# The second part's last turn: all projections ahead of the last output products; the tables' exponentials beside the Toeplitz evictions from turn 13 on

## The chip, the cores and the metric

One Trainium2 chip, all 8 of its cores, one program. Each core takes half of one batch element (4096 of 8192 tokens) with a halo. The time is that of the slowest core, in microseconds of the device.

## What is computed

One layer of a hybrid encoder: a bidirectional state space model (32 groups of 16 channels, 64 complex states) beside a 2-D neighbourhood attention with a learned position bias, then an output projection and a gated per-layer embedding. Cut to what matters here:

```
hn = rms_norm(h, norm_pre);  u_s, z_s, q, k, v, z_n = split(hn @ w_in)
y_s = s5_bidirectional(u_s, ...)          # scan in both directions, then gelu, glu, * silu(z_s)
scores = q . k * scale + bias(rpb)        # 8 x 16 window, clamped at the borders
y_n = softmax(scores) v * silu(z_n)
h = h + rms_norm(concat(y_s, y_n) @ w_out, norm_post)
h = h + sigmoid(h @ w_ple_gate) * rms_norm(p @ w_ple, ple_norm)
```

The bias enters as a factor: exp(scores + bias) = exp(scores) * exp(bias). exp(bias) is a table for each of four head pairs (128 x 3584, bf16), loaded as bias and turned into its exponential on the chip.

## The kernel before

The program has four parts that follow each other on every engine: `block_u` (projections u and z, matrices of the state space model), `block_m` (projections k, v, q, z_n interleaved with the state space model), `block_a` (attention) and `block_t` (output projection and the rest). The change lies in `block_m`; the spans of the trace that matter are some 540 to 690 us for it and 690 us on for `block_a`.

`block_m` runs 17 turns, k = 0 to 16. In each turn all engines go through the same list:

- Eight projections, `unit(8 * k)` to `unit(8 * k + 7)`, of 8 matmuls of 128x512 each (`L962`, `L964`). Even turns have four of q and four of z_n (named n), odd turns four of k and four of v. ScalarE evicts k and q by Copy and takes the Tanh of n; VectorE evicts v and finishes n. Three banks go round for them: projection n reuses the bank of n - 3.
- For turns 0 to 15, the state space model of group pair k: four B products, four C products, the states Z, four Toeplitz products T (`L1049`, `L1050`). ScalarE evicts B (`L909`), C (`L918`) and T (`L930`); B, C and T go through two banks in turn, so that a product waits for the eviction of the one two before it. VectorE also reads T, for lag zero (`lag0`, `L1203`), after ScalarE has evicted the bank, and then runs `twist`, `scan`, `untwist`. SP then sends the states to ST by four DMAs (`L757`).
- For turns 1 to 16, two output products of group pair k - 1 (`outputs`, from `L1000` on), which need ST; both use bank 2, evicted by ScalarE into ysb (`L941`). Their order in a turn: g2 = 0, then projection 8k + 7, then g2 = 1.

`table(k + 1)` on ScalarE, between the C and the T loop, makes the rotation table of the next turn with two Sin and a Square (`L860` to `L863`); from k = 15 on it does nothing. VectorE makes the next turn's matrices and angles, and every second turn normalises x for the coming projections (`normed`, even turns up to 14).

The four exponential tables of the attention overlay the buffers of x. POOL requests them at k = 11, 13, 15 and 17 (`L846`), each when projection 8k - 1, the last of turn k - 1, is complete; so the fourth waits for projection 135, the last of all. `bias(piece)` on ScalarE (`L895`) takes the exponential of a quarter of a table in place, pieces 0 to 11 for the first three tables. The fourth table's four pieces stand in `block_a`, one ahead of each of the score exponentials 8 to 11 (`L1418`). In `block_a` ScalarE takes exp of the scores (`L1427`), VectorE multiplies by the table (`L1514`), PE multiplies by V.

When turn 15's last T product and output product are complete, SP requests the first q, k and v for the attention ahead of the states' DMA of turn 15.

Of the kernel before, what the change touches and what calls it, by code (L numbers as in the profile page):

```python
# [614 lines left out]
def unit_of(n):  # L615

    if n < 8:
        return ("k", "v")[n // 4], -1, n % 4
    i, m = (n - 8) // 16, (n - 8) % 16
    return "kvqn"[m // 4], i, m % 4  # L620


def block_m(c, P, U):
# [5 lines left out]
    with ExitStack() as st:  # L629
# [90 lines left out]
        def halves(i):  # L720
            return ((i, slice(0, 4), slice(4, 8)), (i + 1, slice(4, 8), slice(0, 4)))
# [127 lines left out]
        def act_prog(q):  # L849
            U.act(q)  # L850
            e = c.act.on(q)

            def table(k):
                if k >= 16:
                    return
                e.wait_ge(s_y, k + 1)
                e.wait_ge(s_rt, k)
                if k >= 2:
                    e.wait_ge(s_post, k - 1)
                q.activation(out=rt[k % 2][:, 1, :], in_=ya[:], func=AF.Sin, scale=TWO_PI * (1.0 - 1e-6)).then_inc(s_sin, 1)  # L860
                q.activation(out=yb[:], in_=ya[:], func=AF.Sin, scale=PI).then_inc(s_sin, 1)
                e.wait_ge(s_sin, 3 * k + 2)
                q.activation(out=yb[:], in_=yb[:], func=AF.Square).then_inc(s_sin, 1)  # L863

            def unit(n):
                nm, i, idx = unit_of(n)
                k = ("p", n)
                if nm == "v":
                    return
                B.wait_full(e, k)  # L870
                if nm == "k":
                    if i >= 0:
                        d_k.wait(e, i)
                    B.emptied(k, q.activation(out=Ks[:, idx, :], in_=B.f32(k), func=AF.Copy))
                elif nm == "q":
                    src = B.f32(k).rearrange("p (c r j) -> p c r j", c=8, r=8)
                    e.wait_ge(s_one, 11)
                    for m, (t, a, b) in enumerate(halves(i)):
                        if t >= 2:
                            d_q[t % 2].wait(e, t // 2 - 1)  # L880
                        dst = Qg[t % 2][:, idx, :].rearrange("p (c r j) -> p c r j", c=8, r=8)
                        ins = q.activation(out=dst[:, :, b, :], in_=src[:, :, a, :], func=AF.Copy)
                        if m:
                            B.emptied(k, ins)
                else:
                    m = n // 16 * 4 + idx
                    e.wait_ge(s_qn, 4 * i + idx - 1)
                    q.activation(out=tz[idx % 2][:], in_=B.f32(k), func=AF.Tanh, scale=0.5).then_inc(s_tz, 1)

            def bias(piece):  # L890
                hp, at = piece // 4, piece % 4
                if at == 0:
                    P.d_tab[hp].wait(e, 0)
                t = xb[(21 + hp) % NX][:].rearrange("p a b -> p (a b)")[:, 896 * at:896 * at + 896]
                q.activation(out=t, in_=t, func=AF.Exp).then_inc(P.s_tab, 1)  # L895

            table(0)
            B.wait_read(e, ("z", 15, 1))
            for k in range(17):
                unit(8 * k)  # L900
                for dg in range(4):
                    if k >= 15:
                        bias(8 * (k - 15) + dg)
                    if k < 16:
                        kk = ("B", k, dg)
                        B.wait_full(e, kk)
                        if k >= 1:
                            B.wait_full(e, ("Z", k - 1))
                        B.emptied(kk, q.activation(out=Bs[:, dg].rearrange("p a b -> p (a b)"), in_=B.f32(kk), func=AF.Copy))  # L909
                    if dg % 2:  # L910
                        unit(8 * k + 1 + dg // 2)
                for dg in range(4):
                    if k == 15:
                        bias(4 + dg)
                    if k < 16:
                        kk = ("C", k, dg)
                        B.wait_full(e, kk)
                        B.emptied(kk, q.activation(out=Cs[k % 3][:, dg, 1:5, :].rearrange("p a b -> p (a b)"), in_=B.f32(kk),  # L918
                                                   func=AF.Copy))
                    if dg % 2:  # L920
                        unit(8 * k + 3 + dg // 2)
                table(k + 1)
                for dg in range(4):
                    if k < 16:
                        kk = ("T", k, dg)
                        B.wait_full(e, kk)
                        if k >= 2:
                            B.wait_full(e, ("y", k - 2, 1))
                        d = dg // 2
                        B.emptied(kk, q.activation(out=Ts[k % 2][:, dg % 2, 1 + 3 * d:4 + 3 * d, :].rearrange("p a b -> p (a b)"),  # L930
                                                   in_=B.f32(kk)[:, 128:512], func=AF.Copy))
                    if dg % 2:
                        unit(8 * k + 5 + dg // 2)
                for g2 in range(2):
                    if k >= 1:
                        kk = ("y", k - 1, g2)
                        b = (2 * (k - 1) + g2) % 4
                        B.wait_full(e, kk)
                        if k >= 3:
                            d_y[b].wait(e, (k - 1) // 2 - 1)  # L940
                        B.emptied(kk, q.activation(out=ysb[b][:], in_=B.f32(kk), func=AF.Copy))  # L941
                    if g2 == 0:
                        unit(8 * k + 7)

        def pe_prog(q):
# [68 lines left out]
            for k in range(17):  # L1014
                unit(8 * k)
                if k == 0:
                    e.wait_ge(s_one, 8)
                    B.wait_read(e, ("z", 15, 0))
                    B.wait_read(e, ("z", 15, 1))
                M, m, C = MM[k % 2], mt[k % 2], Cs[k % 3]  # L1020
                for dg in range(4):
                    if k < 16:
                        kk = ("B", k, dg)
                        e.wait_ge(s_mm, 4 * k + dg + 1)
                        d_mt[k % 2].wait(e, k // 2)
                        B.wait_empty(e, kk)
                        B.filled(kk, q.matmul(B.f32(kk), lhsT=m[:, 1, dg, :], rhs=M[:, dg, 1:5, :].rearrange("p a b -> p (a b)"),
                                              start=True, stop=True))
                    if dg % 2:
                        unit(8 * k + 1 + dg // 2)  # L1030
                for dg in range(4):
                    if k < 16:
                        kk = ("C", k, dg)
                        d_C[k % 3].wait(e, 2 * (k // 3) + 1)
                        B.wait_empty(e, kk)
                        for col, sl in ((0, 3), (1, 2), (2, 1), (3, 0)):
                            ins = q.matmul(B.f32(kk)[:, 128 * col:128 * col + 128], lhsT=M[:, dg, sl, :], rhs=C[:, dg, 0, :],
                                           start=True, stop=True)
                        B.filled(kk, ins)
                    if dg % 2:  # L1040
                        unit(8 * k + 3 + dg // 2)
                if k < 16:
                    states(k)
                for dg in range(4):
                    if k < 16:
                        kk = ("T", k, dg)
                        B.wait_read(e, ("C", k, dg))
                        B.wait_empty(e, kk)
                        q.matmul(B.f32(kk)[:, 0:128], lhsT=m[:, 0, dg, :], rhs=C[:, dg, 4, :], start=True, stop=True)  # L1049
                        B.filled(kk, q.matmul(B.f32(kk)[:, 128:512], lhsT=m[:, 0, dg, :],  # L1050
                                              rhs=C[:, dg, 0:3, :].rearrange("p a b -> p (a b)"), start=True, stop=True))
                    if dg % 2:
                        unit(8 * k + 5 + dg // 2)
                for g2 in range(2):
                    if k >= 1:
                        outputs(k - 1, g2)
                    if g2 == 0:
                        unit(8 * k + 7)

        def dve_prog(q):  # L1060
# [935 lines left out]
```

## Time and profile before

| | us |
|---|---|
| median of 3 runs | 1173.74 (1172.33 to 1199.09) |
| profiled execution | 1167.09 |
| its span, slowest core (7) | 1165.5 |
| spans of the eight cores | 1148.9 to 1165.5 |
| PE busy | 999.0 (86%) |
| VectorE busy | 869.2 (75%) |
| ScalarE busy | 638.8 (55%) |
| POOL busy | 178.3 (15%) |

The span goes from the first to the last instruction of the slowest core. Busy shares are means over four parts with different limits, so what one turn is worth has to be read in that turn. "Releaser" is what ended an engine's idle time before an instruction. PE, DVE, ACT, POOL and SP are TensorE, VectorE, ScalarE, GpSimd and SyncE.

### The profile page before, as it was taken

The page shows a single profiled execution, that of the slowest core. Times are in us where ns is not written, and L with a number is a line of the kernel's source. Part 1 is how long each engine was busy: PE and PEld are TensorE (multiplying, and loading weights), DVE is VectorE, ACT ScalarE, POOL GpSimd, SP SyncE. Part 2 cuts the span into 40 slices and gives each one's busy share as a digit, 9 for nine tenths or more (in the row PEclk, how much of TensorE's full clock was granted, in tenths as well). Part 3 has the DMA queues.
Part 4 walks back from the last instruction along what each step waited for, and adds up shares of the span by engine and source line. Part 5 has one row for each costly group of instructions (what it writes and reads, how often), then busy time and mean ns, then how long its engine had stood idle before and what let it go on. Part 6 is the DMA issues. An engine that isn't in the chain of part 4 may idle for free.

```text
span 1165.5 us, 21238 instructions; the slowest of 8 cores (1148.9 to 1165.5 us)
## 1 busy us (share of the span) xinstructions
PE 999.0 (86%) x6480; PEld 494.8 (42%) x6480; DVE 869.2 (75%) x1360; ACT 638.8 (55%) x1020; POOL 178.3 (15%) x236
## 2 busy tenths in 40 slices
PE   4788968998699889898998877777758999999995
PEld 1333423444355555454554434434423444444442
DVE  0387948995787887878878536878856999999973
ACT  2425523333355454455444659999956666666552
POOL 2000000021000000000000000000001555555554
PEclk8989989998899999999989987989969999999998
DMA  9978996897633444344442395967474777777653
GB/s 139 210 141 163 179 208 120 211 188 172 133 109 102 134 158 125 96 115 126 145 137 92 84 297 200 230 187 204 86 192 95 172 181 178 166 184 177 146 163 109
DMA packets 119774, 182.22 MB, mean 156 GB/s; under 512 B 51952, under 2 KB 88816, under 8 KB 115696
## 3 DMA queue, kind: packets, MB, share of 16 engines
q1 hardware_dynamic: 111088, 136.43, 39.6%
q0 software_dynamic: 8576, 44.44, 23.8%
q8 instruction: 55, 0.90, 0.3%
q14 instruction: 55, 0.45, 0.1%
HBM read 153.69 MB, written 61.08 MB: 184 GB/s over the span
## 4 chain that ended last, share of the span: by engine, by line
PE 38%; DVE 30%; DMA 11%; issue 11%; ACT 6%; SPq 1%; DVEq 1%; POOL 1%; POOLq 0%; ACTq 0%
PE ps L1736 10%; PE ps L1769 9%; PE ps L964 4%; PE ps L1484 4%; PE ps L1453 3%; DMA u_d<-sb_ust 3%; DMA sb_cst<-cst 3%; DVE sb_R L1171 2%; DVE sb_tt L1157 2%; PE ps L1748 2%; ACT sb_E L1427 2%; PE ps L1759 2%; DVE sb_ust L442 2%; DVE sb_MM L1120 2%; DVE sb_m L418 2%
## 5 line engine op out<-in xcount | busy, mean ns | idle before, releaser
L407 PE MATMUL ps<-sb_x,sb_wu 128*128 128x512 bf16 x480 | 113.2, 396 | 19.1 <-DVE sb_ust L442 15.3
L1769 PE MATMUL ps<-sb_wgate,sb_h1T 128*128 128x512 bf16 x512 | 115.7, 379 | 4.4 <-ACT sb_sg L1711 4.4
L1427 ACT ACTIVATE sb_E<-ps 128x1024 bf16<-128x1024 f32 (+5 forms) x144 | 107.6, 810 | 4.5 <-PE ps L1453 4.3
L1514 DVE TENSOR_TENSOR sb_E<-sb_E,sb_x 128x1024 bf16<-128x1024 bf16 (+3 forms) x128 | 71.3, 592 | 38.1 <-ACT sb_E L1427 37.6
L1453 PE MATMUL ps<-sb_Qb,sb_Kb 64*128 64x256 bf16 (+3 forms) x544 | 52.6, 267 | 39.1 <-ACT sb_E L1427 35.4
L1663 POOL TENSOR_TENSOR sb_et<-sb_et,sb_h 128x1024 f32<-128x1024 f32 x32 | 75.4, 2356 | 63.3 <-DVE sb_h L1799 57.1
L1484 PE MATMUL ps<-sb_E,sb_Vb 128*64 128x256 bf16 (+4 forms) x1088 | 81.6, 270 | 2.3 <-issue 0.9
L407 PEld LDWEIGHTS ps<-sb_x,sb_wu 128*128 128x128 bf16 x480 | 48.3, 101 | 82.8 <-issue 31.9
L1769 PEld LDWEIGHTS ps<-sb_wgate,sb_h1T 128*128 128x128 bf16 x512 | 49.9, 98 | 65.3 <-issue 5.4
L1706 ACT ACTIVATE sb_h1b<-sb_h 128x1024 bf16<-128x1024 f32 x32 | 33.8, 1057 | 79.5 <-DVE sb_h L1799 79.5
L1736 PE MATMUL ps<-sb_wout,sb_mixn 128*128 128x512 bf16 x256 | 67.9, 389 | 9.2 <-DVE sb_h L1795 4.8
L964 PE MATMUL ps<-sb_x,sb_wk 128*128 128x512 bf16 x288 | 69.3, 384 | 4.1 <-DVE sb_Vs L1084 2.6
L962 PE MATMUL ps<-sb_wv,sb_x 128*128 128x512 bf16 x288 | 69.6, 386 | 0.0
L1736 PE MATMUL ps<-sb_wout,sb_x 128*128 128x512 bf16 x256 | 67.5, 387 | 0.0
L964 PE MATMUL ps<-sb_x,sb_wn 128*128 128x512 bf16 x256 | 66.8, 410 | 0.0
L407 PE MATMUL ps<-sb_x,sb_wz 128*128 128x512 bf16 x256 | 58.7, 386 | 7.5 <-DVE sb_ust L442 7.5
L1484 PEld LDWEIGHTS ps<-sb_E,sb_Vb 128*64 128x64 bf16 x1088 | 48.8, 117 | 29.8 <-issue 28.0
L964 PE MATMUL ps<-sb_x,sb_wq 128*128 128x512 bf16 x256 | 60.1, 379 | 1.0 <-DVE sb_Vs L1084 1.0
L364 ACT ACTIVATE sb_sq<-sb_x 128x2048 bf16<-128x2048 bf16 x32 | 59.2, 1897 | 0.0
L1811 DVE SCALAR_TENSOR_TENSOR sb_x<-sb_tzs,sb_x 128x512 bf16<-128x512 bf16 x32 | 53.4, 1670 | 5.7 <-ACT sb_tzs L1691 5.7
L1795 DVE SCALAR_TENSOR_TENSOR sb_h<-ps,sb_rr,sb_npost 128x1024 f32<-128x1024 f32 x32 | 41.0, 1280 | 21.8 <-POOL sb_rr L1658 21.8
L930 ACT ACTIVATE sb_Ts<-ps 128x384 bf16<-128x384 f32 x64 | 28.9, 485 | 49.5 <-PE ps L1050 49.5
(201 smaller groups left out, 2027.1 us busy)
## 6 DMA issues: line engine op xcount, KB each, us to landing
sb_xo<-xo SPq DMA_DIRECT2D x32, 512.0 KB, 5.5
out<-sb_et SPq DMA_DIRECT2D x32, 512.0 KB, 5.7
sb_x<-xs POOLq DMA_DIRECT2D x15, 1024.0 KB, 12.9
sb_x<-xn POOLq DMA_DIRECT2D x9, 1024.0 KB, 12.1
u_d<-sb_ust SPq DMA_DIRECT2D x128, 64.0 KB, 8.5
sb_Ub<-u_d SPq DMA_DIRECT2D x32, 256.0 KB, 4.0
v_d<-sb_Vs SPq DMA_DIRECT2D x9, 768.0 KB, 6.0
sb_Vb<-v_d SPq DMA_DIRECT2D x9, 768.0 KB, 6.2
```

The costliest lines, as they stand in the source:

```text
L364: q.activation(out=sq[s % 2][:, 4 * h:4 * h + 4, :], in_=xb[s % NX][:, 4 * h:4 * h + 4, :], func=AF.Square).then_inc(s_sq, 1)
L407: ins = q.matmul(B.pair(k)[:, (ct % 2) * 512:(ct % 2) * 512 + 512], lhsT=w[:, kt, ct * 128:(ct + 1) * 128], rhs=x[:, kt, :], start=(kt == ...
L962: ins = q.matmul(B.f32(k), lhsT=x[:, kt, cs], rhs=wv[:, kt, :], start=(kt == 0), stop=(kt == 7))
L964: ins = q.matmul(B.f32(k), lhsT=W[nm][:, kt, cs], rhs=x[:, kt, :], start=(kt == 0), stop=(kt == 7))
L1427: B.emptied(k, q.activation(out=E[n % NE][:, 0:2 * m].rearrange("p (h m) -> p h m", h=2), in_=B.pair(k).rearrange("p (h m) -> p h m", h=2) ...
L1453: ins = q.matmul(B.pair(k)[:, 512 * h + kb * nq:512 * h + kb * nq + nq], lhsT=Kb[(i + kb) % 3][rows, hp, 128 * s:128 * s + 128], rhs=rhs, ...
L1484: ins = q.matmul(ps[rows, o0:o0 + c7], lhsT=lhsT, rhs=E[n % NE][:, x0:x0 + c7], start=(n % 4 == 0 and kb == 0), stop=(n % 4 == 3 and kb == ...
L1514: q.tensor_tensor(out=ev, in0=ev, in1=tv, op=ALU.mult).then_inc(s_prob, 1)
L1663: q.tensor_tensor(out=et[u % NO][:], in0=et[u % NO][:], in1=h1[u % NH][:], op=ALU.add).then_inc(s["fin"], 1)
L1736: ins = q.matmul(B.pair(k)[:, 512 * h:512 * h + 512], lhsT=lhsT, rhs=X.wout[:, (kt + 4) % 8, 512 * h:512 * h + 512], start=(kt == 0), stop ...
L1769: ins = q.matmul(B.pair(k)[:, 512 * h:512 * h + 512], lhsT=h1T[t % 2][:, kt, :], rhs=X.wgate[:, kt, 512 * h:512 * h + 512], start=(kt == 0 ...
L1811: q.scalar_tensor_tensor(out=z, in0=tz[n % 2][:], scalar=1.0, in1=z, op0=ALU.add, op1=ALU.mult).then_inc(s["yz"], 1)
```

## The change

Two things in `block_m`, in ScalarE's and PE's programs, and with the same instructions as before:

- The exponentials of pieces 0 to 7 move. Before, pieces 0 to 3 stood one ahead of each B eviction of turn 15 and 4 to 7 ahead of each C eviction. After, pieces 0 and 1 stand ahead of the first and third T eviction of turn 13, 2 and 3 likewise in turn 14, and 4 to 7 ahead of the four T evictions of turn 15. Pieces 8 to 11 stay in turn 16, where there are no B products.
- In turn 16 projection 135 moves ahead of both output products, on PE and on ScalarE. VectorE, SP and POOL keep their programs.

```diff
--- before.py
+++ after.py
@@ -899,8 +899,8 @@
             for k in range(17):
                 unit(8 * k)
                 for dg in range(4):
-                    if k >= 15:
-                        bias(8 * (k - 15) + dg)
+                    if k == 16:
+                        bias(8 + dg)
                     if k < 16:
                         kk = ("B", k, dg)
                         B.wait_full(e, kk)
@@ -910,8 +910,6 @@
                     if dg % 2:
                         unit(8 * k + 1 + dg // 2)
                 for dg in range(4):
-                    if k == 15:
-                        bias(4 + dg)
                     if k < 16:
                         kk = ("C", k, dg)
                         B.wait_full(e, kk)
@@ -921,6 +919,10 @@
                         unit(8 * k + 3 + dg // 2)
                 table(k + 1)
                 for dg in range(4):
+                    if k in (13, 14) and dg % 2 == 0:
+                        bias(2 * (k - 13) + dg // 2)
+                    if k == 15:
+                        bias(4 + dg)
                     if k < 16:
                         kk = ("T", k, dg)
                         B.wait_full(e, kk)
@@ -931,6 +933,8 @@
                                                    in_=B.f32(kk)[:, 128:512], func=AF.Copy))
                     if dg % 2:
                         unit(8 * k + 5 + dg // 2)
+                if k == 16:
+                    unit(8 * k + 7)
                 for g2 in range(2):
                     if k >= 1:
                         kk = ("y", k - 1, g2)
@@ -939,7 +943,7 @@
                         if k >= 3:
                             d_y[b].wait(e, (k - 1) // 2 - 1)
                         B.emptied(kk, q.activation(out=ysb[b][:], in_=B.f32(kk), func=AF.Copy))
-                    if g2 == 0:
+                    if g2 == 0 and k < 16:
                         unit(8 * k + 7)
 
         def pe_prog(q):
@@ -1051,10 +1055,12 @@
                                               rhs=C[:, dg, 0:3, :].rearrange("p a b -> p (a b)"), start=True, stop=True))
                     if dg % 2:
                         unit(8 * k + 5 + dg // 2)
+                if k == 16:
+                    unit(8 * k + 7)
                 for g2 in range(2):
                     if k >= 1:
                         outputs(k - 1, g2)
-                    if g2 == 0:
+                    if g2 == 0 and k < 16:
                         unit(8 * k + 7)
 
         def dve_prog(q):
```

## Rows read from the trace of the kernel before

**Rows 1.** Spans and mean granted clock by core.

```profile
core 3: 1162.7 us, clock 0.951
...
core 7: 1165.5 us, clock 0.943
```

**Rows 2.** Busy time by stretch, core 7, turns 13 and 15; header names columns.

```profile
core 7: us, PE busy (x) PEld busy (x) DVE busy (x) ACT busy (x) POOL busy (x), PEclk, DMA share, GB/s
592.70:614.60 21.90, 21.90 (x159) 12.71 (x157) 15.93 (x37) 10.70 (x21) 0.00 (x0) 1.00 0.57 152
641.80:668.30 26.50, 22.45 (x157) 12.60 (x155) 12.73 (x29) 16.99 (x27) 0.00 (x0) 1.00 0.34 90
```

**Rows 3.** Timeline, PE, turns 13, 15: start, us, engine, line, operation, count, [idle].

```profile
592.78 1.89 PE L964 MATMUL ps<-sb_x,sb_wk 128*128 128x512 bf16 x8
...
641.78 1.89 PE L964 MATMUL ps<-sb_x,sb_wk 128*128 128x512 bf16 x8
...
647.31 0.38 PE L1027 MATMUL ps<-sb_MM,sb_mt 128*128 128x512 bf16 x1 [1.48 <-ACT sb_Bs L909]
```

**Rows 4.** Timeline of ACT, turns 13 to 15.

```profile
604.55 0.52 ACT L863 ACTIVATE sb_yb<-sb_yb 128x384 f32<-128x384 f32 x1
606.32 0.87 ACT L930 ACTIVATE sb_Ts<-ps 128x384 bf16<-128x384 f32 x2 [1.25 <-PE ps L1050]
...
628.35 0.85 ACT L930 ACTIVATE sb_Ts<-ps 128x384 bf16<-128x384 f32 x2
...
644.43 1.28 ACT L895 ACT_TABLE_LOAD   x1
645.73 0.95 ACT L895 ACTIVATE sb_x<-sb_x 128x896 bf16<-128x896 bf16 x1
646.59 0.58 ACT L909 ACTIVATE sb_Bs<-ps 128x512 bf16<-128x512 f32 x1
...
660.00 0.87 ACT L930 ACTIVATE sb_Ts<-ps 128x384 bf16<-128x384 f32 x2 [2.10 <-PE ps L1050]
```

**Rows 5.** Timeline of PE, turn 16 and the first scores.

```profile
673.00 3.61 PE L964 MATMUL ps<-sb_x,sb_wq 128*128 128x512 bf16 x16 [1.04 <-DVE sb_Vs L1084]
676.45 5.34 PE L964 MATMUL ps<-sb_x,sb_wn 128*128 128x512 bf16 x24
683.14 0.38 PE L1000 MATMUL ps<-sb_Ub,sb_Ts 128*128 128x512 bf16 x1 [1.35 <-DMA sb_ST<-sb_Hs]
...
684.46 1.89 PE L964 MATMUL ps<-sb_x,sb_wn 128*128 128x512 bf16 x8
...
688.84 0.67 PE L1453 MATMUL ps<-sb_Qb,sb_Kb 64*128 64x128 bf16 x8 [0.98 <-ACT sb_ysb L941]
```

**Rows 6.** Line 846 (POOL's table requests), and ACT's timeline behind the last.

```profile
L846 POOL DMA_DIRECT2D sb_x<-tab x4: 528/528/528, 542.4 to 686.9; - x4
...
DMA to landing us min/median/max: 7.0/7.2/13.2
...
700.20 0.95 ACT L1418 ACTIVATE sb_x<-sb_x 128x896 bf16<-128x896 bf16 x1 [4.29 <-DMA sb_x<-tab]
```

**Rows 7.** Timeline of DVE, T loops of turns 13 and 14.

```profile
606.91 0.29 DVE L1203 TENSOR_TENSOR sb_tm<-ps,sb_cst 128x128 f32<-128x128 f32 x1 [2.71 <-ACT sb_Ts L930]
...
607.90 0.29 DVE L1203 TENSOR_TENSOR sb_tm<-ps,sb_cst 128x128 f32<-128x128 f32 x1 [0.24 <-DVE sb_tm L1207]
...
632.52 0.29 DVE L1203 TENSOR_TENSOR sb_tm<-ps,sb_cst 128x128 f32<-128x128 f32 x1 [0.76 <-DVE sb_zg L1096]
```

**Rows 8.** Timelines of ACT and DVE on core 3, turn 13.

```profile
603.03 0.85 ACT L930 ACTIVATE sb_Ts<-ps 128x384 bf16<-128x384 f32 x2
...
603.61 0.29 DVE L1203 TENSOR_TENSOR sb_tm<-ps,sb_cst 128x128 f32<-128x128 f32 x1 [1.64 <-ACT sb_Ts L930]
```

**Rows 9.** Busy time by stretch, core 7, around the last table (columns as Rows 2).

```profile
687.60:700.20 12.60, 5.63 (x94) 3.38 (x92) 3.48 (x10) 6.81 (x12) 0.00 (x0) 0.66 1.00 273
706.00:708.00 2.00, 1.80 (x28) 1.09 (x29) 1.33 (x4) 1.65 (x4) 0.00 (x0) 0.50 0.26 104
```


## The prediction

> **What bounds the kernel now.** I read the spans by core first [rows 1], because the time is that of the slowest core: core 7 with 1165.5 us. All numbers below are its own unless core 3 is named. Then I cut the second part into its turns [rows 2]. Turns 13 and 15 do the same projections (k and v) and the same Toeplitz work; turn 15 even has less of VectorE's (no matrices and angles for a next turn). Yet turn 13 lasts 21.9 us with PE busy throughout, and turn 15 lasts 26.5 us with PE busy for 22.45. PE's timeline says where the four us are [rows 3]: in turn 15 PE stands idle in the B and C loops, the first time for 1.48 us, 26.5 - 22.45 = 4.05 in all, before a bank that ScalarE has not yet emptied. ScalarE's timeline says why [rows 4]: a table load of 1.28 us, and then before each eviction a table exponential. So turn 15 is bound by ScalarE, turn 13 by PE. Even turns are bound by VectorE. At the end of turn 16 PE waits 1.35 us for the last states [rows 5], and behind turn 16 the third part starts and stops: ScalarE idles 4.29 us for the fourth exponential table [rows 6], which POOL may request only when the last projection (135) is complete.
>
> **The sum.** I follow the first eviction of the T loop, "T0", because VectorE's chain (lag zero, twist, scan, untwist, then the states' DMA) hangs on it.
>
> 1. *Turn 15, B and C loops: eight exponentials leave.* From the first projection matmul to T0 turn 13 takes 606.32 - 592.78 = 13.54 us, turn 15 660.00 - 641.78 = 18.22 [rows 3, 4]. Without the exponentials turn 15 should take what turn 13 takes: gain 4.68 us. VectorE does not hold it there, having less to do.
>
> 2. *Turn 13, T loop: two exponentials and the table load come in.* The load takes 1.28 us and an exponential puts the next eviction off by 646.59 - 645.73 = 0.86 [rows 4]; with the gaps 2.17 us. The first stands between the Square that ends at 605.07 and T0 at 606.32, where ScalarE idled for 1.25 us. T0 comes 0.92 late. VectorE had been waiting 2.71 us for that very eviction [rows 7], so the 0.92 us go into its chain, and that chain decides turn 14. Cost 0.92; bounds 0 (nothing, if PE and VectorE made it up) and 2.17 (no slack). The upper bound is real elsewhere: on core 3 the T evictions follow the Square with no idle time, and VectorE waited 1.64 us for them [rows 8]. The second exponential sits before T2, whose lag zero is due 4 us later: nothing. The first table was requested at 542.4 [rows 6] and lies there since turn 11, so the wait for it costs nothing.
>
> 3. *Turn 14: two exponentials and two table loads more.* Turn 13 leaves exp's set active, so turn 14's Sin needs its own set back, and the next exponential needs exp's. T0 was evicted at 628.35 [rows 4]; plus 2 x 1.30 and 0.86 it starts at 631.81 and ends at 632.30. VectorE, busy with the normalisation of x, reads it at 632.52 [rows 7], so it is hidden, with about 0.1 us to spare after the semaphore's way. Cost 0; without that cover up to 3.46. The one before T2 delays an eviction that VectorE wants 4 us later. The tanh of the T loop needs no load of its own: in turn 16 tanh follows exponentials and none is in the trace.
>
> 4. *Turn 15, T loop: four exponentials.* ScalarE idles 2.10 us before T0 even now, and has no Sin here, so the first is free. In turn 13 the two evictions took 0.87 together, some 0.45 apart, and VectorE turns to T1 607.90 - 606.91 = 1.0 us after T0 [rows 7]. With 0.86 between, T1 is 0.3 us late. The other two lie before T2 and T3, wanted 4 us later. Cost 0.3; bounds 0 and 0.86.
>
> 5. *Turn 16: projection 135 ahead of both output products.* Until now: 134, wait of 1.35, outputs g2=0, 135 (starting 684.46), outputs g2=1 [rows 5]. Projections 130 and 131 took 676.45 - 673.00 = 3.45, so one takes 1.73. 135 would start at 676.45 + 3 x 1.73 = 681.64 instead of 684.46: 2.82 us earlier. It covers the wait for the states. But the two output products now follow each other through one bank, and the second must wait for the eviction of the first, which 135 used to cover. The nearest row is the same bank's next handover, 0.98 us [rows 5]. One product takes 684.46 - 683.14 = 1.32. The scores therefore start at 681.64 + 1.73 + 1.32 + 0.98 + 1.32 = 687.0 instead of 684.46 + 1.73 + 1.32 = 687.5, only 0.5 us earlier. But scores don't set the time: the fourth table does. POOL's request comes 0.7 us after 135 and moves with it, so ScalarE, 4.29 us idle there, gets 2.8 us back if the transfer still takes 13.2 us. Every later stage waits on what precedes it, so nothing gives it back. SP's queue issues the last stores after the outputs' evictions, half a us earlier than now; they fall 5 us behind the table's request, not 3.
>
> Sum: 4.68 - 0.92 - 0 - 0.3 + 2.82 = **6.3 us faster**. Against the profiled execution, 1167.09 (span 1165.5), that is 1160.8. The median of the runs, 1173.74, lies 6.65 above it; I carry the same difference over: **1167.4 us**. Core 3 would lose up to 2.17 in step 2, and so ends below 1162.7 - 5.0 = 1157.7, still under core 7's 1159.2.
>
> **Two rules weighed.** Row: the table load takes 1.28 us, the Copy before it ends where it starts and the exponential begins 0.02 us behind it [rows 4]. The Trainium skill, "ScalarE: Activation LUTs", section "What ACT_TABLE_LOAD costs", puts a switch at about 2.66 us, load and drain together, and its section on table sets advises grouping calls by set, which this change undoes. With 2.66 turn 13 would lose 1.4 us more and turn 14 2.8 more, and the gain would be 2.1 us. The row shows no second half, so I go by the row; the rival below is worked out from rows alone.
>
> Row: the table's 896 KB took 13.2 us beside a full backlog and 7.0 to 7.2 alone [rows 6], and it landed while six us of other transfers were still to come [rows 9]. That agrees with the Trainium skill, "DMA: Bandwidth & Descriptors", section "Queues, rings and completion order": each engine takes turns between the queues it has work for.
>
> **Rivals.**
>
> *A. The table lands no earlier relative to the rest.* The 16 DMA engines are busy at a share of 1.00 from 687.6 to 700.2 [rows 9], with loads for the third part that SP has issued. If the table's end is set by them and not by its own start, step 5 gives nothing: 3.5 us faster, 1170.3. For: saturation. Against: 13.2 us is far from the end of the queue. Chance 0.18.
>
> *B. The switches cost more than the row.* If each puts ScalarE back by twice 1.28, turn 13 loses 1.28 more and turn 14, where the cover has only 0.1 us left, 2.5: 2.5 us faster, 1171.2. For: no cover is left there. Against: the row's exponential starts right behind its load [rows 4]. Chance 0.09.
>
> *C. Slower: the table is served last.* Asked for earlier, it could stand behind SP's whole backlog. The DMA share drops, to 0.26, only at 706 [rows 9], that is 46 us behind T0. T0 moves to 656.2, plus 0.3, and the table would land at 702.5 and not 700.1: 2.4 us slower, 1176.1. It decides from a transfer of 19.5 us on. Against: now it overtakes that backlog. Chance 0.04.
>
> *D. More.* If the table finds freer engines (7.2 us), ScalarE's own chain decides: it now stands idle 4.29 us, and it is ready 0.5 us earlier, so step 5 is at most 0.5 + 4.29 = 4.8. Sum 8.3 us, 1165.4. Chance 0.07.
>
> *E. It does nothing,* because another core or stage decides. Eight cores run the same turns within 1.5% [rows 1], all later stages are chained, so 0.02.
>
> **How the numbers follow.** The forecast has 0.60. The cases span 8.3 to 2.5 us of gain, 1165.4 to 1171.2. Onto this comes the scatter of the base: the profiled execution and the median differ by 6.65 us, of which I allow half, 3.3, below, and somewhat less, 2.5, above, C being left out. Range 1162.1 to 1173.7. Faster or slower by over 2% (23 us, about what a measurement of this kernel can tell from no change) needs nearly four times the sum: 0.01 and 0.01; within 2%: 0.98.
>
> **What would show it.** Step 1: turn 15 from its first projection to T0 near 13.5 us, no PE wait for ScalarE in its B and C loops. Step 2: one table load in turn 13, T0 about 0.9 us later after the turn's first projection. Step 3: two loads in turn 14, VectorE's first lag zero on time. Step 4: lag zero of T1 0.3 us late. Step 5: no wait for the states, a wait of about 1 us between the last two output products, POOL's last table request 6.3 us earlier, the transfer near 13 us, ScalarE's idle time before it about 4.29 + 0.5 - 2.8 = 2.0. It is wrong if turn 14 stretches, if PE's clock falls (0.50 for some us behind idle stretches now) where it did not, or if the last transfer grows.

## The result, and the profile after

| | before | changed |
|---|---|---|
| median of 23 runs each, us | 1172.69 | 1169.51 |
| ratio, with its 95% interval | | 0.9966 (0.9952 to 0.9981) |
| profiled execution's slowest core, us | 1165.5 (core 7) | 1168.2 (core 4) |

The change makes the kernel faster by 0.34%, some 4.0 us, clear of the scatter and well within 2%. The forecast was 6.3 us and 1167.4 us. The ratio counts fast runs only; the medians are over all runs.

The profiled spans point the other way, and that has to be cleared up before any row is read. Spans by core, changed kernel:

```profile
core 0: 1149.3 us, clock 0.950
...
core 4: 1168.2 us, clock 0.944
...
core 7: 1153.0 us, clock 0.955
```

Against [rows 1] the slowest core is another one, and slower than core 7 was before. The instructions up to turn 12 are the same in both kernels, yet turn 13's first B eviction comes at 588.3 us in the first profiled execution before and at 592.9 in the first one after (means of the eight cores); over all twelve profiled executions it lies between 588.3 and 594.9. So one span says nothing about a change of 4 us. I therefore use differences inside an execution: in ScalarE's and VectorE's timelines I took, on each of the eight cores, when turn 13's, 14's and 15's first B product is evicted, when turn 15's first T product is ("T0"), when VectorE starts its last write of turn 15's states, 0.42 us long ("H"), when the fourth table's first exponential starts, and when the attention's 17th score exponential starts. Means over the cores, us, of two executions of each kernel (the second pair comes from the experiments below):

```
stretch                              before   again   changed   again
turn 13 (B of 13 to B of 14)          22.23   21.98     25.36   25.09
turn 14 (B of 14 to B of 15)          29.62   29.03     25.83   25.93
B of 15 to T0 of 15                   13.94   13.75     11.46   11.46
T0 of 15 to H                         15.47   15.48     15.70   15.70
H to the fourth table's exponential   24.61   25.04     23.76   23.50
from there to the 17th score exp.      9.21    9.22      9.21    9.21
sum                                  115.09  114.50    111.33  110.89
```

The sum falls by 114.80 - 111.11 = 3.7 us, which agrees with the timing (its interval goes from 2.2 to 5.6 us). The two executions of a kernel agree within 0.6 us. Behind the 17th exponential the kernel before takes 454.06 and 454.13 us and the changed one 454.99 and 454.80, so the gain arises in the stretches of the table, and 0.8 us of it may be given back behind them. No run follows that up.

**Turn 13** pays more than forecast. ScalarE's timeline, changed kernel, core 4:

```profile
610.43 0.52 ACT L863 ACTIVATE sb_yb<-sb_yb 128x384 f32<-128x384 f32 x1
610.97 1.28 ACT L895 ACT_TABLE_LOAD   x1
612.27 0.95 ACT L895 ACTIVATE sb_x<-sb_x 128x896 bf16<-128x896 bf16 x1
613.12 0.85 ACT L932 ACTIVATE sb_Ts<-ps 128x384 bf16<-128x384 f32 x2
```

Against [rows 4] the idle time before T0 is gone: Square, table load, exponential and T0 stand in one row. Load and exponential take 613.12 - 610.97 = 2.15. VectorE (same core; the second row is turn 14's) waited 3.90 us for T0. Before, it had waited 2.71 us on core 7 [rows 7], but only 1.8 in the mean of the cores; now it waits 3.90 on all of them:

```profile
613.70 0.29 DVE L1209 TENSOR_TENSOR sb_tm<-ps,sb_cst 128x128 f32<-128x128 f32 x1 [3.90 <-ACT sb_Ts L932]
...
639.32 0.29 DVE L1209 TENSOR_TENSOR sb_tm<-ps,sb_cst 128x128 f32<-128x128 f32 x1 [0.76 <-ACT sb_Ts L932]
```

**Turn 14** takes two table loads, one for Sin and one for exp, and on this core VectorE's first lag zero (639.32 above) follows the T eviction without the 0.76 us of idle time having grown. ScalarE, core 4:

```profile
633.68 1.28 ACT L860 ACT_TABLE_LOAD   x1 [0.95 <-DVE sb_ya L1142]
634.97 0.52 ACT L860 ACTIVATE sb_rt<-sb_ya 128x384 f32<-128x384 f32 x1
...
636.55 1.28 ACT L895 ACT_TABLE_LOAD   x1
637.84 0.95 ACT L895 ACTIVATE sb_x<-sb_x 128x896 bf16<-128x896 bf16 x1
638.70 0.85 ACT L932 ACTIVATE sb_Ts<-ps 128x384 bf16<-128x384 f32 x2
```

That holds on cores 4, 5 and 7. On the other five T0 comes too late by 0.7 us for VectorE, as on core 0 (and on four of the eight cores in the second execution):

```profile
623.99 0.29 DVE L1209 TENSOR_TENSOR sb_tm<-ps,sb_cst 128x128 f32<-128x128 f32 x1 [1.47 <-ACT sb_Ts L932]
```

**Turn 15** has lost its stalls. Busy time of the stretches of turn 13 and turn 15, core 4 (columns as in [rows 2]):

```profile
597.80:621.60 23.80, 21.91 (x151) 12.58 (x154) 16.63 (x39) 13.65 (x24) 0.00 (x0) 1.00 0.52 140
648.90:671.00 22.10, 21.76 (x152) 12.61 (x154) 12.54 (x30) 12.47 (x22) 0.00 (x0) 1.00 0.43 108
```

PE stands for only 0.34 us of turn 15's 22.10, where it stood for 4.05 of 26.5 on core 7. Something else went with the stalls, which core 7 did not show before: in the three executions with the exponentials in turn 15's B and C loops, PE's clock falls early in turn 15 on 15 of 24 cores, and in the nine others on none of 72. Core 4 before:

```profile
642.60:645.80 3.20, 2.96 (x8) 1.11 (x9) 0.00 (x0) 3.20 (x6) 0.00 (x0) 0.50 0.25 76
```

ScalarE's first exponential of the T loop fits into its idle time, which is still 2.65 us; each later one pushes the next eviction back:

```profile
657.72 1.08 ACT L916 ACTIVATE sb_Cs<-ps 128x512 bf16<-128x512 f32 x2
658.67 0.96 ACT L895 ACTIVATE sb_x<-sb_x 128x896 bf16<-128x896 bf16 x1
662.28 0.49 ACT L932 ACTIVATE sb_Ts<-ps 128x384 bf16<-128x384 f32 x1 [2.65 <-PE ps L1054]
662.67 0.94 ACT L895 ACTIVATE sb_x<-sb_x 128x896 bf16<-128x896 bf16 x1
663.51 0.48 ACT L932 ACTIVATE sb_Ts<-ps 128x384 bf16<-128x384 f32 x1
```

**Turn 16.** PE's timeline, core 4. The four n projections are one row now, the states are still waited for (1.43 us on this core, not visibly on most), and the second output product waits 0.89 us for the eviction of the first:

```profile
678.95 7.07 PE L968 MATMUL ps<-sb_x,sb_wn 128*128 128x512 bf16 x31
687.45 0.38 PE L1004 MATMUL ps<-sb_Ub,sb_Ts 128*128 128x512 bf16 x1 [1.43 <-DMA sb_ST<-sb_Hs]
...
689.82 0.38 PE L1004 MATMUL ps<-sb_Ub,sb_Ts 128*128 128x512 bf16 x1 [0.89 <-ACT sb_ysb L945]
...
692.19 0.67 PE L1459 MATMUL ps<-sb_Qb,sb_Kb 64*128 64x128 bf16 x8 [0.70 <-ACT sb_ysb L945]
```

POOL's last table request, the time to its landing (the largest of the four) and ScalarE's wait for it, core 4:

```profile
686.56 0.53 POOL L846 DMA_DIRECT2D sb_x<-tab  x1 [37.90 <-PE ps L968]
...
DMA to landing us min/median/max: 8.4/8.7/16.1
...
702.72 0.95 ACT L1424 ACTIVATE sb_x<-sb_x 128x896 bf16<-128x896 bf16 x1 [3.64 <-DMA sb_x<-tab]
```

Against [rows 6]: the transfer is 16.1 us long, not 13.2.

### The profile page after: what moved, and what is told of

The parts are those of the page before. It is cut to its first block, busy times and chain, and to the rows that moved or that the text cites. A ratio compares the mean times of both kernels' runs of the same rounds, so it can differ in the third digit from the quotient of the medians.

```text
span 1168.2 us, 21148 instructions; the slowest of 8 cores (1149.3 to 1168.2 us)
## 1 busy us (share of the span) xinstructions
PE 992.2 (85%) x6388; PEld 494.9 (42%) x6480; DVE 869.3 (74%) x1360; ACT 641.2 (55%) x1022; POOL 178.5 (15%) x236
## 4 chain that ended last, share of the span: by engine, by line
PE 40%; DVE 29%; DMA 12%; issue 11%; ACT 5%; DVEq 1%; SPq 1%; POOL 1%; POOLq 0%; ACTq 0%
PE ps L1742 9%; PE ps L1775 9%; PE ps L968 6%; PE ps L1490 4%; DMA u_d<-sb_ust 3%; PE ps L1459 3%; DMA sb_cst<-cst 3%; PE ps L1754 2%; ACT sb_E L1433 2%; DVE sb_R L1177 2%; DVE sb_tt L1163 2%; DVE sb_ust L442 2%; PE ps L1765 2%; DVE sb_m L418 2%; DVE sb_MM L1126 2%
## 5 line engine op out<-in xcount | busy, mean ns | idle before, releaser
L407 PE MATMUL ps<-sb_x,sb_wz 128*128 128x512 bf16 x252 | 61.4, 400 | 11.1 <-DVE sb_ust L442 10.6
L966 PE MATMUL ps<-sb_wv,sb_x 128*128 128x512 bf16 x271 | 67.2, 386 | 0.8
L1490 PEld LDWEIGHTS ps<-sb_E,sb_Vb 128*64 128x64 bf16 x1088 | 48.3, 116 | 29.1 <-issue 27.2
```

The source lines that it names most:

```text
L407: ins = q.matmul(B.pair(k)[:, (ct % 2) * 512:(ct % 2) * 512 + 512], lhsT=w[:, kt, ct * 128:(ct + 1) * 128], rhs=x[:, kt, :], start=(kt == ...
L966: ins = q.matmul(B.f32(k), lhsT=x[:, kt, cs], rhs=wv[:, kt, :], start=(kt == 0), stop=(kt == 7))
L1490: ins = q.matmul(ps[rows, o0:o0 + c7], lhsT=lhsT, rhs=E[n % NE][:, x0:x0 + c7], start=(n % 4 == 0 and kb == 0), stop=(n % 4 == 3 and kb == ...
```

## The experiments

Each row of the next table is one profiled execution, means over eight cores. "B15-T0" is the stretch from B of 15 to T0 of 15, "H to table" (the end piece) that from H to the fourth table's first exponential. "Transfer" is the fourth table's, from POOL's request to landing; "none" means that its exponential stands inside the attention's own work, with nothing waited for.

```
kernel                     turn 13  turn 14  B15-T0    H to table   transfer   H to 17th exp.
before, again              21.98    29.03    13.75     25.04        13.6       34.26
turn 16's order alone      21.89    30.19    14.20     23.70        15.0       32.92
exponentials alone         25.23    25.65    11.58     25.34        14.6       34.55
changed, again             25.09    25.93    11.46     23.50        14.8       32.71
one table switch           22.15    26.97    11.35     23.23        14.6       32.44
SP's loads deferred        25.53    25.82    11.46     20.87        12.0       32.00
table requested at 131     24.88    26.24    11.35     none         10.5       36.24
that and one switch        22.10    27.47    11.23     none         10.2       36.36
table at 133, one switch   22.09    27.20    11.23     none         12.9       29.66
deferred and one switch    21.98    26.49    11.46     20.59        11.9       31.85
```

### The two halves apart

First kernel: only this, on PE and likewise on ScalarE, on top of the kernel before.

```diff
+                if k == 16:
+                    unit(8 * k + 7)
                 for g2 in range(2):
...
-                    if g2 == 0:
+                    if g2 == 0 and k < 16:
                         unit(8 * k + 7)
```

> The kernel before with the second half of the change alone: in turn 16 projection 135 ahead of both output products. I measure a stretch as the mean over the 8 cores from turn 13's first B eviction to the first exponential of the fourth table: 105.9 us before, 102.1 with the whole change; its end piece, from the last states written by VectorE in turn 15 to that exponential, is 24.6 and 23.8. My theory after the result: the request for the fourth table comes some 2.2 us earlier, but its transfer, 13.8 us before, takes 15.1, as it now starts deeper in the attention's first loads: end piece near 23.7, stretch near 105.0, 0.9 us faster. Rival, the forecast's step 5: the transfer keeps its 13.8 us and the end piece shrinks by 2.2 to 2.8, to about 22. Second rival: the longer transfer comes from the moved exponentials, then it is 13.8 here too.

Measured: ratio 0.9958 (0.9926 to 0.9989); end piece 23.70, transfer 15.0, as expected; sum of the stretches 114.68, about what it was, because turns 14 and 15 were long here: PE's clock fell in both on seven of the eight cores, against five and three in the two executions before. The transfer is longer although no exponential has moved, so the second rival fell as the only cause.

Second kernel: the changed one with turn 16's old order.

> The first half of the change alone: the table exponentials moved, turn 16 in the old order. Theory: the parts add up, so the end piece stays at 24.6 and the transfer at 13.8, and the stretch is shorter by what the whole change gained up to turn 15's T loop, 3.1 us less 0.2: 103.0. Turn 13 (its first B eviction to turn 14's) is 3.1 us longer than before (22.2 to 25.3), since ScalarE's load and exponential hold up VectorE's first lag zero. Rival: the two halves disturb each other, then the end piece is not 24.6.

Measured: ratio 0.9989 (0.9952 to 1.0025), which alone tells nothing; B of 13 to H 78.15 us against 81.26 and 80.24 before, end piece 25.34 (24.6 expected). So the halves add. The exponentials bring 78.26 - 80.75 = -2.5 us (changed twice against before twice), the order of turn 16 brings the rest of 3.7.

The transfer needs care. Old order, three executions: 13.8, 13.6, 14.6. New order, four: 15.1, 14.8, 15.0, 14.6. Means 14.0 and 14.9. The request stands 2.35 us nearer to H (8.66 against 24.61 - 13.81 = 10.80, 11.49 and 10.75), and the end piece is 1.45 us shorter (23.55 against 25.0). The 0.9 us between them is given back in the transfer. With executions of one order that differ by up to 1 us, the size is not sure, and neither is how much of it is the order alone: the longest of the old order, 14.6, is the run with the exponentials moved. The two repeats:

> The kernel before once more, for the scatter of the fourth table's transfer between executions: 13.8 us in the mean of the cores in the first execution. If the longer transfer of the new order (15.1, 15.0, 14.6) is an effect of the order, this one is near 14 and the end piece near 24.6; if it is scatter, it may be 15 here.

> The changed kernel once more, for the same scatter: transfer 15.1 us, end piece 23.8, stretch 102.1 in the first execution. Theory: within 0.5 us of each. Turn 13: T0 two us later than before on cores where PE had kept pace, and PE's clock down for one projection there in some cores and not in others, as before.

### What turn 13's table switch costs

```diff
-                    if k in (13, 14) and dg % 2 == 0:
-                        bias(2 * (k - 13) + dg // 2)
-                    if k == 15:
-                        bias(4 + dg)
+                    if k in (14, 15):
+                        bias(4 * (k - 14) + dg)
```

> The whole change, but pieces 0 to 3 all in turn 14's T loop (one ahead of each T eviction) and none in turn 13: one table switch instead of three, the same 12 exponentials. Theory (the loss against the forecast sits in turn 13, where the switch delays VectorE's chain by 2.1 us on cores without slack and PE's clock falls behind the longer wait): turn 13 back at 22.2 us, turn 14's T0 only 2.2 us later than before and hidden by the normalisation, stretch 102.1 - 2.6 = 99.5. Rival: turn 14 has slack of 3 us on PE and absorbs what turn 13 loses, then the stretch stays at 102.1. Second rival, the price of a switch as the forecast's case B: the gain is larger, 5 us or more.

Measured: ratio to the kernel before 0.9914 (0.988 to 0.9948); stretch up to the table 99.40 (99.5 expected); turn 13 22.15. ScalarE's timeline, turns 13 and 14 of its slowest core:

```profile
603.12 0.52 ACT L860 ACTIVATE sb_rt<-sb_ya 128x384 f32<-128x384 f32 x1 [2.48 <-DVE sb_ya L1140]
...
604.58 0.85 ACT L930 ACTIVATE sb_Ts<-ps 128x384 bf16<-128x384 f32 x2
...
626.72 1.28 ACT L895 ACT_TABLE_LOAD   x1
628.01 0.95 ACT L895 ACTIVATE sb_x<-sb_x 128x896 bf16<-128x896 bf16 x1
628.87 0.47 ACT L930 ACTIVATE sb_Ts<-ps 128x384 bf16<-128x384 f32 x1
```

Turn 13 has no load, and T0 follows the Square. In turn 14 the load and an exponential stand before T0 and VectorE's normalisation hides them on all cores, with 1.4 us between T0's end and the first lag zero; two loads and an exponential it hid only on the cores named above. B of 13 to T0 of 15 takes 60.5 us; it takes 62.6 with the change (mean of two). So the two exponentials of turn 13, with their load and the load that Sin then needs, cost 2.1 us net in the mean. They buy nothing: turn 14 has room for all four.

### Clock or wait

Turns 13 and 14 differ between cores of one execution of the changed kernel. PE on core 0, turns 13 and 14:

```profile
598.11 0.22 PE L1053 MATMUL ps<-sb_Cs,sb_mt 128*128 128x128 bf16 x1 [1.64 <-DVE sb_tm L1209]
...
599.31 3.05 PE L966 MATMUL ps<-sb_wv,sb_x 128*128 128x512 bf16 x8
...
624.43 0.22 PE L1053 MATMUL ps<-sb_Cs,sb_mt 128*128 128x128 bf16 x1 [1.96 <-DVE sb_tm L1209]
...
625.64 1.89 PE L968 MATMUL ps<-sb_x,sb_wn 128*128 128x512 bf16 x8
```

and on core 4:

```profile
614.14 0.22 PE L1053 MATMUL ps<-sb_Cs,sb_mt 128*128 128x128 bf16 x1 [1.14 <-DVE sb_tm L1209]
...
615.34 1.89 PE L966 MATMUL ps<-sb_wv,sb_x 128*128 128x512 bf16 x8
...
639.76 0.22 PE L1053 MATMUL ps<-sb_Cs,sb_mt 128*128 128x128 bf16 x1 [2.94 <-DVE sb_tm L1209]
...
641.10 3.44 PE L968 MATMUL ps<-sb_x,sb_wn 128*128 128x512 bf16 x8
```

Core 0 waits 1.64 us in turn 13 for VectorE to read T0 and free its bank, and its next projection takes 3.05 us; core 4 waits 1.14 and its projection takes the usual 1.89. In turn 14 it is the other way round: 1.96 us and full speed, 2.94 us and 3.44. Granted clock on core 0 in these two places (columns as before):

```profile
599.20:602.50 3.30, 3.30 (x11) 1.29 (x10) 2.50 (x6) 0.49 (x1) 0.00 (x0) 0.60 0.62 252
...
626.00:631.70 5.70, 5.70 (x46) 3.44 (x44) 4.60 (x12) 2.19 (x4) 0.53 (x1) 1.00 0.01 3
```

A mean of 0.60 is a mixture of the two levels, 1.2 and 2.4 GHz. From T0 of 13 to B of 14 takes 12.52 us on core 0 and 10.84 on core 4; from B of 14 to T0 of 14 takes 13.80 and 14.73. So a fall of the clock in turn 13 costs 1.68 there. The next turn gives most of it back, as the clock does not fall in turn 14 on core 0: from B of 13 to B of 15 core 0 takes 50.65 us and core 4 51.13, and to T0 of 15 core 0 takes 62.58 and core 4 62.14.

The length of the wait alone doesn't decide. In the kernel before PE waits 2.9 us in turn 14 on all 16 cores of the two executions, and the clock falls on 11 of them. What sorts the cores is how long their turn 12 took (B of 12 to B of 13). In the five executions with exponentials in turn 13, the clock falls in turn 13 on all 22 cores whose turn 12 took 25.2 to 26.49 us and on none of the 18 where it took 26.51 to 26.9; those 18, and two of the 22 (core 6 of the changed kernel is one), fall in turn 14. Without exponentials in turn 13 it falls there on none of 56 cores. All this was read from cores, not made by an experiment.

It also means that the gain isn't the same on all cores. From B of 13 to T0 of 15 the kernel before takes 63.4 us on cores whose clock stays up in turns 14 and 15 and up to 67.0 where it falls in both; the changed one takes 62.1 to 62.7 on all but two cores, and these two take 63.8 and 64.4. With one switch it is 59.6 to 61.5. How often the clock falls is thus a part of every mean above.

### What the fourth table waits for

SP's loads moved, on top of the changed kernel:

```diff
             loadz(q, 0)
+            M.last_stores(e, q)
             loadq(q, 1)
             loadk(q, 2)
             loadv(q, 2)
             loadz(q, 1)
             loadq(q, 2)
-            M.last_stores(e, q)
             M.stored(e)
```

> The whole change, but SP requests five of the attention's loads (q of 1 and 2, k, v of 2, z of 1; 2.8 MB) behind the second part's last stores and not ahead of them. Theory (the fourth table's transfer is long because it shares the DMA engines with these loads): the transfer falls from 15.1 us to about 10, ScalarE's wait of some 3 us for it goes, the end piece falls from 23.8 to about 21, where ScalarE's own work sets it; the 16 items behind it (9.2 us to the 17th score exponential) may grow if the k and q of block 2 come late. Rival: the transfer stays near 15 us, then it is not the loads that it competes with.

Measured: ratio 0.99 (0.9846 to 0.9953; few runs); transfer 12.0 (10 expected), end piece 20.87. ScalarE's wait for the table is 2.10 us here on core 7, and a new one of 1.30 us stands before the block whose k and q were deferred:

```profile
701.09 0.95 ACT L1424 ACTIVATE sb_x<-sb_x 128x896 bf16<-128x896 bf16 x1 [2.10 <-DMA sb_x<-tab]
...
711.70 0.81 ACT L1433 ACTIVATE sb_E<-ps 128x768 bf16<-128x768 f32 x1 [1.30 <-PE ps L1459]
```

From the table to the 17th exponential it takes 11.12 us, not 9.21. Net 32.0 against 32.8: 0.8 us of the 2.8 is left. The table does share the engines with these loads; taking them away moves the wait. The timing shows a larger gain, but from few runs, and its interval overlaps that of the change alone.

Next, the table asked for earlier. It gets a place of its own, so that its request needn't wait for projection 135:

```diff
-        wq, wn = [sbt(nc, st, n, [128, 8, 512], BF16) for n in ("wq", "wn")]
-        sbt(nc, st, "gap0", [128, KV_AT - nc.sbuf_base], U8)
+        wn = sbt(nc, st, "wn", [128, 8, 512], BF16)
+        sbt(nc, st, "gap0", [128, KV_AT - 8192 - nc.sbuf_base], U8)
+        wq = sbt(nc, st, "wq", [128, 8, 512], BF16)
...
-                    B.wait_full(e, ("p", 8 * k - 1))
-                    if i + 4 <= 7:
+                    B.wait_full(e, ("p", 8 * k - 1 if k < 17 else 131))
+                    if k == 17:
+                        P.d_tab[3].start(q.dma_start(out=P.tab3[:], in_=dr["tab"][:, 3584 * 3:3584 * 4]))
+                    elif i + 4 <= 7:
...
-        tab8 = sbt(nc, st, "tab8", [128, 4, 896], BF16)
+        tab3 = P.tab3 = sbt(nc, st, "tab3", [128, 3584], BF16)
+        tab8 = P.x[0][:].rearrange("p a b -> p (a b)")[:, 0:3584].rearrange("p (a b) -> p a b", a=4)
```

(and the fourth part's buffers each one further on).

> The whole change with the fourth table requested behind projection 131 and not 135 (its own place in memory). Theory: ScalarE's wait for it, 4.0 us in the mean of the cores, goes; end piece 23.8 - 4.0 = 19.7, stretch 98.1. Rival: the transfer is longer by as much as it starts earlier (6.9 us), because the DMA engines have the same work to do before it; then the end piece stays at 23.8.

> One switch (pieces 0 to 3 in turn 14 alone) and the fourth table taken out of the way of projection 135: it gets the place that the q weights leave, so POOL may request it when projection 131, the last q, is complete, four projections earlier; the half-size table of the last block moves to the buffer that the fourth table had. Stretch 99.4 us with one switch alone. Theory (the third part's start waits for the transfer and for nothing else): ScalarE's remaining wait of 3.1 us goes, stretch 96.3, some 3 us faster than with one switch alone, about 9.5 us faster than the kernel before if nothing gives it back (0.992 of it). Rival: the transfer now meets the states' DMA and the attention's first loads; then the last output products start later and the stretch stays near 99.

Measured: 0.9996 (0.9975 to 1.0017) and 0.9993 (0.9965 to 1.0022). The theory fell. The rival named for the combined version has the mechanism, but the stretch did not stay near 99: it grew to 103.7 (and to 105.2 with three switches). PE, table requested behind 131, core 4:

```profile
683.70 0.58 PE L1007 MATMUL ps<-sb_Ub,sb_Ts 128*128 128x512 bf16 x1 [3.63 <-DMA sb_ST<-sb_Hs]
...
687.31 0.59 PE L1007 MATMUL ps<-sb_Ub,sb_Ts 128*128 128x512 bf16 x1 [0.89 <-ACT sb_ysb L948]
```

The last output products wait 3.63 us for the states' DMA although 135 now stands ahead of them: the first of them is evicted 15.7 us behind H, not 9.7. The table arrives in 10.5 us and nobody waits for it, but the four small transfers that carry the states (32 KB each) have become the late ones: the last lands 12.4 us behind H, against 6.1 with the change alone. H to the 17th exponential is 36.2 us against 32.8, 3.4 lost.

Third place: behind projection 133, when the states have all but landed (only the number 131 becomes 133).

> One switch, and the fourth table in its own place as in the run before, but requested behind projection 133: 3.5 us ahead of the changed kernel's request, 3.5 us behind that of the version that asked at 131 and met the states' DMA. I take the time from VectorE's last states in turn 15 to the attention's 17th score exponential: 33.8 us before, 33.0 with the change, 32.4 with one switch, 36.3 with the request at 131. Theory (the states' DMA lands 6.7 us behind VectorE and the table, asked for 5.2 us behind it, no longer holds it up, while ScalarE's wait of 3.1 us for the table goes): 29.4. Rival: any earlier request takes the DMA engines from the states or from k and q of block 2, and the time stays at 32.4 or more.

Measured: ratio 0.9918 (0.9889 to 0.9947), median 1162.46; H to the 17th exponential 29.66, 29.4 expected; sum of the stretches 105.87 us, 8.9 below the kernel before. The buffers lie as in the two runs before, so it was the moment of the request that cost them their gain, not the new places. ScalarE, its slowest core: the last two evictions of the output products, and the table's exponential with no wait before it.

```profile
690.75 0.60 ACT L946 ACTIVATE sb_ysb<-ps 128x512 bf16<-128x512 f32 x1 [2.11 <-PE ps L1014]
693.40 0.60 ACT L946 ACTIVATE sb_ysb<-ps 128x512 bf16<-128x512 f32 x1 [2.05 <-PE ps L1014]
...
698.96 1.28 ACT L1414 ACT_TABLE_LOAD   x1
...
701.05 0.93 ACT L1428 ACTIVATE sb_tab<-sb_tab 128x896 bf16<-128x896 bf16 x1
```

The last run joins the two cheap edits:

> One switch (pieces 0 to 3 in turn 14), and SP's five later loads behind the last stores: the two edits that were fastest alone. Same measure: 32.4 us with one switch alone, 32.0 with the deferred loads alone (against 33.0 with the change). Theory, the two add: turns 13 to 15 as with one switch, then 31.4, in all some 3.7 us faster than the changed kernel, 0.991 to 0.993 of the kernel before. Rival: what the table gains is lost at the 17th exponential, where k and q of block 2 come late: 32.4 or more, no better than one switch alone.

Measured: ratio 0.994 (0.9918 to 0.9963); 31.85. 31.4 was expected and 32.44 is what one switch alone takes, so the edits add only in part: 0.6 us of the 0.8 us that the deferred loads gave on their own. The intervals of the timings overlap and don't rank these three kernels. The time from H to the 17th exponential does: 29.66 with the table at 133, then 31.85, then 32.44. The sums of the stretches, 105.9, 107.5 and 108.6, have the same order, but they hold the chance of the clock in turn 14.

## Why the forecast came out as it did

The sign, the range and the place were right; the size was 6.3 us for 3.7 to 4.0. Two of its own signs of being wrong came true: PE's clock fell in turn 13 where it had not, and the last transfer grew. There was luck as well. The base came out at 1172.69 and not 1173.74, which brought 1167.4 nearer to 1169.51 than the gain alone would have. By its steps, changed twice against before twice:

1. *Turn 15, B and C loops.* Forecast -4.68. T0 of 15 comes 13.85 us behind the turn's first B eviction before, 11.46 after. But before, a load and an exponential stood ahead of that eviction too: 2.15 us more. Together -4.5, against 4.68 forecast. In the mean it held, with luck in it: core 7 was one of the cores whose clock had stayed up before (13.4 us from B to T0, where the others took 14.2 to 14.3), and after the change half of the cores reach T0 in 11.0 us and half in 11.9. The forecast had neither effect in it, and the two came out nearly even.

2. *Turn 13.* Forecast +0.92, from core 7's idle time of 1.25 us. This term was mis-sized. From B of 13 to T0 it is 11.26 before and 13.45 after, +2.2, which is the upper bound that the step gave with core 3 as its witness, 2.17. ScalarE's idle time before T0 was 1.25 us on core 7 and 0 to 0.23 us on the 15 other cores of the two executions. Core 7 had fallen behind in turn 12 (27.85 us, where the others of its execution took 25.2 to 26.9), which is part of why it was the slowest core, and that same lag was the slack that I counted on. Then PE's clock falls on 9 of the 16 cores, which the step left out: T0 of 13 to B of 14 +0.9. Turn 13 in all +3.1.

3. *Turn 14.* Forecast 0. The cover held on 7 of 16 cores; on the other 9, those whose clock had fallen in turn 13, it was 0.7 us short (VectorE waits 1.43 to 1.48 us, not 0.76). The run with one switch shows turn 14 unchanged (26.97 against 29.33 - 2.15 = 27.2). With the change it is 1.3 us shorter all the same. PE waits 1.96 us there, not 2.94, on the cores that come in late, and its clock falls on 8 of the 16 cores instead of 11; how much of the 1.3 us each explains is open. Turns 13 and 14 together +1.8 against 0.92.

4. *Turn 15, T loop.* Forecast +0.3, measured 15.70 - 15.475 = +0.23. Held.

5. *Turn 16.* Forecast -2.82, measured -1.2 between these executions, -1.45 over all executions of either order. Two parts of the term were off. The request moves by 2.35 us, not 2.8: again core 7 had the longest wait for the states, 1.35 us; the others of that execution had 0.5 to 1.3 where it shows. And the transfer gave some 0.9 us back. That is rival A's direction at a third of its size, and the run with the loads deferred shows that the table does share the engines with them (12.0 us, not 15). The wait between the output products was there, 0.89 against 0.98 forecast, and cost nothing, as said.

The sum, -4.5 + 1.8 + 0.2 - 1.2 = -3.7.

Rival B (a switch costs twice its row) fell: load and exponential put T0 off by 2.15, which is the row's 1.28 + 0.86. What the Trainium skill, "ScalarE: Activation LUTs", section "What ACT_TABLE_LOAD costs", puts behind the 1283 ns load, a drain of some 1380, doesn't show in this row, where the exponential starts 1.30 us behind the load's start. The same page's section "Table sets: the hidden batching unit" in the Trainium skill advises to batch calls by set. Here that proved right, by 2.1 us. Rival C (the table served last) fell: 13.5 to 16.1 us on the cores of the changed kernel, never 19.5. Rival D (freer engines, 7.2 us) fell too. ScalarE's wait for the table, which its bound was built on, went only when the request was moved further, to 131 or 133.

## What to carry to other kernels

Price a term on all the cores, not on the slowest: what made that core slow in one execution may be the very slack that the term counts on, and the next execution has another slowest core. Where several stages are chained, compare stretches between two events in the same execution; here their sum repeats within 0.6 us, while turn 13 starts up to 6.5 us apart in different executions. A transfer moved earlier on saturated engines must be placed among the others: 3.5 us earlier gained 2.8 us, 6.9 us earlier lost 3.9.

## What the runs showed that I had not expected

A late PE doesn't simply pass its lateness on: a core whose clock falls in turn 13 has a shorter stall in turn 14, and on 20 of 22 such cores the clock stays up there. Waits of 1.64 and 2.94 us were followed by slow projections of 3.05 and 3.44 us, waits of 1.14 and 1.96 on the same two cores were not. But 2.9 us in turn 14 of the kernel before was followed by a fall on 11 of 16 cores only. And one 896 KB table load requested 1.7 us behind H put the output products that wait for four transfers of 32 KB back by some 6 us, though it was itself short (10.5 us).
